# TensorE waits for its own last value matmul before it announces a finished output

## What was changed

A new semaphore `s_out` counts finished outputs. After the last value matmul of an output, TensorE waits until that matmul's own increment of `s_pv` has arrived, and then increments `s_out` with an instruction of its own. ScalarE's copy of the output waits for `s_out` where it waited for `s_pv`. The other waits on `s_pv` stay.

```diff
-        s_tr, s_hi, s_lo, s_pv = (sem(n) for n in ("s_tr", "s_hi", "s_lo", "s_pv"))
+        s_tr, s_hi, s_lo, s_pv, s_out = (sem(n) for n in ("s_tr", "s_hi", "s_lo", "s_pv", "s_out"))
@@ output_copy (ScalarE)
                 o, b = OUT_OF[v], (h % 2) * DH
-                act.wait_ge(s_pv, v + 1)
+                act.wait_ge(s_out, o + 1)
@@ weighted_values (TensorE)
                 ins.then_inc(s_pv, 1)
+                if final:
+                    pe.wait_ge(s_pv, v + 1)
+                    nc.tensor.sem_inc(s_out, 1)
```

## What the kernel has to compute

```python
h = rms_norm(x, norm_gain)                       # x (1, 1024, 1024) float32
parts = split(h @ w_in)                          # q, keys, values, gates of both groups
# NSA heads (8, two groups of keys and values, head width 64), three branches
p = masked_softmax(q @ k.T * scale, mask)
o_nsa = g0 * (p_cmp @ v_cmp) + g1 * (p_slc @ v_slc) + g2 * (p_win @ v_win)
o_nsa = o_nsa * silu(gate_nsa)
# stick-breaking heads (8)
z = q_s @ k_s.T * scale
after = reverse_cumsum(log_sigmoid(-z)) - log_sigmoid(-z)
o_sb = (exp(log_sigmoid(z) + after) @ v_s) * silu(gate_sb)
out = x + concat(o_nsa, o_sb) @ w_out
```

## The kernel as it stood

| what | value |
|---|---|
| median of 3 runs | 1053.1 us (1051.9 to 1054.28) |
| profiled execution, its own time | 1051.9 us |
| its span in the trace | 1050.1 us |
| TensorE matmuls busy | 913.4 us (87%) |
| VectorE busy | 610.0 us (58%) |
| ScalarE busy | 482.0 us (46%) |
| GpSimd busy | 428.0 us (41%) |

### Its profile

The page is one execution under the profiler, slowest core; times in us unless marked ns, Lnnn a source line. Parts: engine busy times, 40 slices in busy tenths (PEclk is TensorE's granted clock), DMA queues, the critical chain, the costliest instruction groups (busy, mean ns, idle before and its releaser), DMA issues. The chain is left out here.

```text
span 1050.1 us, 14523 instructions
## 1 busy us (share of the span) xinstructions
PE 913.4 (87%) x4954; PEld 739.1 (70%) x4954; DVE 610.0 (58%) x937; ACT 482.0 (46%) x1079; POOL 428.0 (41%) x434
## 2 busy tenths in 40 slices
PE   4799988999999999888898988988777777768998
PEld 2588766588788887667777777777665655656886
DVE  6366576721322232467777777777798989892001
ACT  7222322201302111277777777777866667661000
POOL 3111111020202211155565555655678777772210
PEclk9899999979979999989999999999988888888999
DMA  8631323420731537611000301022543434001542
GB/s 259 87 85 47 120 71 89 132 73 2 169 116 61 161 121 200 199 62 42 22 1 22 81 14 28 22 50 53 141 101 81 101 81 100 21 1 41 172 129 100
DMA packets 86344, 90.74 MB, mean 86 GB/s; under 512 B 24000, under 2 KB 71360, under 8 KB 85760
## 3 DMA queue, kind: packets, MB, share of 16 engines
q1 hardware_dynamic: 86272, 89.82, 31.5%
HBM read 61.61 MB, written 27.26 MB: 85 GB/s over the span
## 5 line engine op out<-in xcount | busy, mean ns | idle before, releaser
L965 PE MATMUL psum<-act_hi,w_hi 128*128 128x512 f32 (+1 forms) x624 | 255.7, 410 | 25.4 <-DVE act_lo L778 13.6
L541 POOL TENSOR_TENSOR w_lo<-w_raw,w_hi 128x1024 fp32r<-128x1024 f32 (+1 forms) x39 | 93.5, 2396 | 421.1 <-ACT w_hi L624 410.2
L965 PE MATMUL psum<-act_lo,w_hi 128*128 128x512 f32 (+1 forms) x624 | 248.6, 398 | 0.0
L965 PE MATMUL psum<-act_hi,w_lo 128*128 128x512 f32 (+1 forms) x624 | 247.9, 397 | 0.0
L1094 PE MATMUL psum<-ident,prob 128*128 128x128 f32 (+1 forms) x880 | 159.5, 299 | 57.5 <-DVE pt_lo L926 27.7
L926 DVE TENSOR_TENSOR pt_lo<-psum,pt_hi 128x512 fp32r<-128x512 f32 (+4 forms) x320 | 156.1, 512 | 46.8 <-ACT pt_hi L739 43.6
L739 ACT ACTIVATE pt_hi<-psum 128x512 fp32r<-128x512 f32 (+4 forms) x320 | 139.6, 462 | 61.6 <-PE psum L1094 38.6
L570 POOL TENSOR_SCALAR prob<-prob,row_inv,gate_tok 128x128 f32<-128x128 f32 (+2 forms) x192 | 125.0, 657 | 98.7 <-DVE row_inv L917 95.7
L965 PEld LDWEIGHTS psum<-act_hi,w_hi 128*128 128x128 f32 (+1 forms) x624 | 118.9, 191 | 60.7 <-issue 26.1
L1094 PEld LDWEIGHTS psum<-ident,prob 128*128 128x128 f32 (+1 forms) x880 | 104.7, 148 | 80.0 <-DVE pt_lo L926 39.7
L624 ACT ACTIVATE w_hi<-w_raw 128x1024 fp32r<-128x1024 f32 (+1 forms) x39 | 40.5, 1038 | 251.0 <-PE psum L965 63.0
(11 more groups left out here) (109 smaller groups left out, 1125.2 us busy)
## 6 DMA issues: line engine op xcount, KB each, us to landing
w_raw<-in_w_in_dram SPq DMA_DIRECT2D x30, 512.0 KB, 4.6
q_st<-hl_scratch SPq DMA_DIRECT2D x32, 256.0 KB, 4.2
hl_scratch<-part_hi SPq DMA_DIRECT2D x14, 512.0 KB, 2.6
hl_scratch<-part_lo SPq DMA_DIRECT2D x14, 512.0 KB, 3.0
k_hh<-hl_scratch SPq DMA_DIRECT2D x24, 256.0 KB, 5.7
k_ll<-hl_scratch SPq DMA_DIRECT2D x24, 256.0 KB, 6.6
gate_scratch<-gate_buf SPq DMA_DIRECT2D x8, 512.0 KB, 3.5
val_scratch<-v_buf SPq DMA_DIRECT2D x4, 1024.0 KB, 4.7
```

What stands on the lines that cost most here:

```text
L541: nc.gpsimd.tensor_tensor(w_lo[:, t % 2, :, 0:m], w_raw[:, t % 2, :, 0:m], w_hi[:, t % 2, :, 0:m].bitcast(F32), ALU.subtract).then_inc(s_w ...
L965: ins = mm(ps_s[slot][0:m, c], w[:, t % 2, k, 0:m], a[:, k, c], start=(k == 0 and n == 0), stop=(k == KT - 1 and n == 2))
```

## Forecast, written ahead of the run

TensorE was taken to set the pace in the sparse heads, no engine being full in the stick-breaking heads. Losses of 6.4 us and 1.5 us there summed to 8 us, or 1061 us, range 1054.5 to 1072 us.

## Timing with the edit

Run time went up by 0.62%.

| | before | after |
|---|---|---|
| median of ten runs each | 1053.12 us (1047.3 to 1054.96) | 1057.84 us (1054.13 to 1061.75) |
| ratio, 95% interval | | 1.0062 (1.0036 to 1.0088) |
| span of the profiled execution | 1050.1 us | 1056.8 us |
| from ScalarE's first output copy to its 33rd (sparse heads) | 295.9 us | 302.1 us |
| from there to the output projection (stick-breaking heads) | 202.0 us | 203.2 us |

The kernel became slower, by about 6.5 us by the ratio (0.0062 x 1053.1). Spans of one kernel scatter by some microseconds, much of it in the input projection, which this change doesn't touch: in the two traces it differs by 2.1 us in favour of the kernel after (the first copy is at 456.76 us, before at 458.88 us). So the stretches are taken from copy to copy, ScalarE's line 750, which a trace shows to a hundredth.

The account below looks back on a forecast made before the run.

Parts of the forecast that it names:

- Where it acts: Attention stage, 64 times; sparse heads, with TensorE busy 297.8 of 325 us, were to lose 6.4 us.
- The length of one stop: TensorE at each finished output: next scores start at 506.85 instead of 506.59 and run cold, about 0.30 us lost.
- cold first matmul: First scores matmul after each finished output: takes 0.50 us rather than 0.45 us.
- the increment at 0.05 us: TensorE after each finished output: its increment takes as long again as learning of its end, from 506.80 to 506.85.
- What is swallowed: Sparse heads: TensorE's next wait, 0.16 us for ScalarE, takes part of each stop; some 0.2 us remain, 32 times.
- Stick-breaking heads: Stick-breaking heads: the next wait, 1.62 us for GpSimd, mostly takes the loss in; 1.5 us put there.
- The clock: Granted clock, 0.88 in the later stretch: could move the time by some us either way as TensorE's gaps shift.
- The sum: Whole kernel: 8 us added, giving 1061 us; chance of slower 0.75.
- The strongest rival: Sparse heads: TensorE's 27 us of idle time swallow the whole drain, leaving 1053 us; chance of within 0.2% was 0.17.

## Review

### Why the prediction's sum held, and which of its terms did not

The main cause: with the change TensorE stops at each of its 64 finished outputs, and in the sparse heads, where it sets the pace, 32 stops cost 6.2 us (302.1 against 295.9 us). With all of TensorE's stop kept and ScalarE's copy released as before, the same stretch took 302.0 us once one stretch at the lower granted clock is taken out; so the stop makes the loss there, and the later copy adds no more than some 0.1 us. Made in the sparse heads only, the change had a ratio of 1.0068 (1.0043 to 1.0094), against 1.0062 (1.0036 to 1.0088) made everywhere. One measurement doesn't fit well: the whole stop with a timely copy had a ratio of only 1.0026 (0.9999 to 1.0053). So for the kernel as a whole a share of the later copy isn't ruled out; the account by stretches rests on one traced execution of each kernel.

- **Where it acts.** The prediction put most of the loss into the sparse heads, 6.4 us, since TensorE is busy there for nine tenths of the time. Measured: 6.2 us.
- **The length of one stop: wrong.** It was put at about 0.30 us: 0.21 us for the wait, 0.05 us for the increment, which is the delay seen between a matmul's end and ScalarE's start, and 0.05 us for a cold first matmul. Measured from start to start, the step from the final value matmul to the next scores went from 0.11 to 0.58 us (medians of the 32 outputs), 0.47 us in all. The wait alone makes 0.22 us of it (0.33 us from start to start), as forecast; the increment makes the other 0.25 us, though its own row shows 51 ns; the first matmul took 0.47 us at the place shown, 0.02 us more than before. The step that failed is the increment at 0.05 us. Without it the next weight load began 0.06 us after the end of the last matmul; with it 0.27 us after. Taken to the stretch: the wait alone cost 2.6 us, the wait with the increment 6.2 us.
- **Why the increment is dear.** In the trace the increment is a row of TensorE's sequencer, which starts 0.04 us after the matmul's end and takes 0.05 us. A second such row, the wait of the next scores for their operands, starts 0.10 us later and takes 0.05 us, and 0.03 us behind it the weight load starts: 0.27 us together. In the kernel before, that second row stood 1.1 us ahead of the final value matmul. With the wait alone no such row stands between the matmul and the weight load; the weight load itself carries the wait. The Trainium skill, Perfetto Trace Analysis, in "Sequencer-only Instruction (DRAIN, etc)" and "Tensor Engine Instruction (MATMUL, LD_WEIGHTS)", says that a sequencer instruction waits in the sequencer itself, which takes up the next one only after it has sent its update, while matmuls and weight loads wait in a queue behind it. The 0.06 and 0.27 us agree with that; what fills the 0.10 us between the two rows no run here shows.
- **What is swallowed: right on the mean, not in its shape.** The forecast was 0.2 us left of each stop, because a wait of 0.16 us for ScalarE follows. The mean is 0.19 us (6.2 over 32), but from a longer stop, and unevenly: each head has four outputs, and the steps from one copy to the next grew by 0.1, 0.1, 0.5 and 0.1 to 0.3 us. After the first two outputs almost all of the stop is swallowed by TensorE's next wait for ScalarE's exponentials; these waits fell from 18.4 to 13.0 us in all. The 0.16 us of the matmul's row is not all that such a wait can give: before the same scores the weight load had stood idle for 0.43 us, and of the stop 0.08 us were left there. After the third output all of the stop counts (8.46 us between two copies against 7.96 us). A wait follows there too, for VectorE, but it is as long as before (0.48 us against 0.47 us), because VectorE gets its input by way of value matmuls that TensorE runs behind the stop. Two errors, a stop too short and too little swallowed, cancelled in the sum; that the mean came out is luck.
- **Stick-breaking heads.** 1.5 us were forecast; the stretch grew by 1.2 us in the trace, but 1.1 us of that lie in one of its 31 steps between copies, from the second to the third (7.73 us against 6.59 us), and with the stick-breaking heads untouched that step took 7.64 us too. In the other steps the stop is taken back: from the third copy of a head to the fourth it adds some 0.5 us, and the next step is as much shorter. So the stops cost next to nothing here: what one step loses the next gives back. That the 1.2 us lie near the 1.5 us is luck, and what lengthens that one step isn't known. With the whole stop but a timely copy the stretch was 0.3 us shorter than before. With a copy 0.16 us late and nothing else changed it was 3.9 us longer, so the later copy may have its share here; that was not taken apart.
- **The clock.** It was said to move the time by some microseconds either way. In the stick-breaking heads it fell from 0.82 to 0.79 and TensorE's busy time rose by 7 us, yet the time hardly moved, as TensorE has idle time there. With a late copy and no stop it was 0.79 too, so it isn't shown that the stops lower it. The output projection took 1.4 us longer in the trace after, with the granted clock at 0.97 against 0.98; TensorE had been waiting for the last outputs before it. With the whole stop and a timely copy the projection's 384 matmuls were busy for 88.7 us, before for 88.8 us, so this isn't shown to be the change's.
- **The sum.** 8 us, 1061 us were forecast; 4.7 us by the medians (1057.84 us), 6.5 us by the ratio. The strongest rival, that TensorE's idle time takes in the whole drain, fell: it comes near for the first two outputs of a head, holds in part for the fourth, and fails for the third, whose next wait moves with the stop.

### What to carry to other kernels

In this kernel TensorE's wait for its own last matmul cost it 0.22 us of overlap, and a separate increment behind it, which holds back the next instructions as well, another 0.25 us, five times its own duration. An increment that rides on the last matmul, as `s_pv` does, cost neither: the next scores started 0.11 us after that matmul's start. Before summing stops, look for each one at the next wait of the same engine, and ask whether what it waits for hangs on work behind the stop. If it doesn't, the wait swallows the stop; if it does, the wait moves along and the stop counts in full. A mean over both kinds can be right for the wrong reason.

### What was not expected of the hardware

Two increments on ScalarE between its wait and its copy, 17 ns each by their rows, delayed the copy by 0.16 us, 0.08 us each. And single stretches at the lower granted clock turned up in the sparse heads in four of eight profiled executions, six in all. Each began near the end of a wait of TensorE of 1.5 us for ScalarE's exponentials, 8.1 to 8.6 us behind the first copy of the fourth, sixth or eighth head. Every kernel has that wait there, the kernels before and after too, whose traces show no such stretch. Each cost about 1.5 us, more than the change itself moved in the whole of the stick-breaking heads.
